# The RG-LRU's projections moved in between the units of attention, and the probabilities scaled on VectorE

### What is the reference?

```python
def mixer(l, x):
    h = rms_norm(x, norm1_g[l])
    lru_x, lru_gate, q, kc, vc, ksl, vsl, kwn, vwn, gates = split(h @ w_in[l])   # 512, 512, 512, 6 of 128, 24
    # recurrent half, width 512
    xc = causal_conv4(lru_x) + conv_b
    r = sigmoid(blockdiag(wa) xc + ba);  i = sigmoid(blockdiag(wx) xc + bx)
    log_a = -8 * r * softplus(-lam);     a = exp(log_a)
    u = sqrt(-expm1(2 * log_a)) * (i * xc)
    y_lru = gelu(lru_gate) * scan(h_t = a_t * h_(t-1) + u_t)
    # attention half: 8 heads in 2 groups, head width 64, gated sum of three branches
    # compressed keys (15 blocks of 32), selected keys (all blocks at this length), window keys (all)
    o = g0 * softmax(q kc + bias) vc + g1 * softmax(q ks + bias) vs + g2 * softmax(q kw + bias) vw
    mix = [rms_norm(y_lru), rms_norm(o)]
    return x + mix @ w_out[l]
# layer 0 then has a dense SwiGLU of width 2816, layer 1 a mixture of 8 experts, top 2
```

### Which lines change?

The order of a mixer is turned round. The first three weight pieces are now compressed and selected keys, q, and window keys with gates; the recurrent half's x part is projected as the fifth piece (three quarters ahead of the first score or just at it, the last quarter after it), and all of the recurrent gate's projection, both block-diagonal gates, the convolution and ScalarE's tanh, exp and square root of the recurrence stand between the units. The ring has 8 pieces for a mixer. The product of probabilities and gate over sum goes from GpSimd to VectorE. The compressed scores are made for both groups at once over a block-diagonal key tile (8 products for 32), their weights transposed in 4 transposes for 16. The attention half's share of the output projection now comes first, from a tile of its own, one part of it in unit 6, and the recurrent half's share comes last.

```diff
@@ GpSimd
-                pool.wait_ge(S["decay_ready"], 4 * L)
-                link(pool.tensor_scalar(tt, aa, 1.0, None, ALU.add))
+                gelu_start(0)
                 pool.wait_ge(S["i_tanh"], 4 * L)
                 link(pool.tensor_scalar(ii, ii, 1.0, 0.5, ALU.add, ALU.mult))
                 link(pool.tensor_tensor(ii, ii, xc, ALU.mult))
+                pool.wait_ge(S["decay_ready"], 4 * L)
+                link(pool.tensor_scalar(tt, aa, 1.0, None, ALU.add))
                 link(pool.tensor_tensor(ii, ii, tt, ALU.mult))
                 pool.wait_ge(S["sqrt_t"], L)
                 pool.tensor_tensor(ii, ii, rr, ALU.mult).then_inc(S["mult_ready"], 1)
-                def normal(i):
-                    pool.wait_ge(S["share_ready"], UN * l + i + 1)
...
-                    pool.tensor_tensor(s, s, d.to_broadcast([P, 4, W]), ALU.mult).then_inc(S["p_ready"], 1)
...
+                gelu_start(1)
+                gelu_end(0)
+                gelu_end(1)
                 pool.wait_ge(S["scan_ready"], 4 * L)
                 link(pool.tensor_tensor(xc, gT, tt, ALU.mult))
                 pool.tensor_tensor(tt, xc, xc, ALU.mult).then_inc(S["ysq_ready"], 1)
@@ ScalarE, between the units
                 for i in range(UN):
                     turned(i)
...
+                        gate_copied(0)
                     if i == 2:
-                        act.wait_ge(S["gelu_in"], L)
-                        act.activation(rr, rr, ACT.Tanh, scale=0.7978845608028654).then_inc(S["gelu_th"], 1)
+                        gate_tanh(0, "rgate_done", rr, "r_tanh")
...
+                            act.activation(aa[:, m, :], rr[:, m, :], ACT.Exp, scale=nsp4[:, c:c + 1], bias=nsp4[:, c:c + 1])\
+                                .then_inc(S["decay_ready"], 1)
                     if i == 3:
-                        for c in range(4):
-                            weights_turned(c)
+                        gate_tanh(1, "igate_done", ii, "i_tanh")
...
+                            act.activation(rr[:, m, :], rr[:, m, :], ACT.Tanh, scale=sp2[:, c:c + 1], bias=sp2[:, c:c + 1])\
+                                .then_inc(S["rr_tanh"], 1)
                     if i == 4:
+                        gelu_tanh(0)
                         att_out(0)
                     if i == 5:
...
+                        gate_copied(1)
+                        act.wait_ge(S["rr_tanh"], 4 * L)
+                        act.activation(rr, rr, ACT.Sqrt).then_inc(S["sqrt_t"], 1)
                         att_root(0)
...
                 att_out(1)
+                gelu_tanh(1)
                 att_root(1)
+                act.wait_ge(S["ysq_ready"], L)
+                for m in range(NC_LRU):
+                    act.activation(mixT[:, m, :], xc[:, m, :], ACT.Copy, ...
@@ VectorE
-                    dve.tensor_tensor(d2, d2, gates, ALU.mult).then_inc(S["share_ready"], 1)
+                    link(dve.tensor_tensor(d2, d2, gates, ALU.mult))
+                    s = sS[:, i % 3, 0:4 * W].rearrange("p (n w) -> p n w", n=4)
+                    dve.tensor_tensor(s, s, d.rearrange("p (n a) -> p n a", a=1).to_broadcast([P, 4, W]), ALU.mult)\
+                       .then_inc(S["p_ready"], 1)
...
                 scores(0)
...
+                conv(0)
+                scores(1)
...
                     if i == 0:
+                        conv(1)
+                    if i == 1:
                         dve.wait_ge(S["cs_done"], L)
...
+                dve.wait_ge(S["mult_ready"], L)
+                for m in range(NC_LRU):
+                    dve.tensor_tensor_scan(tt[:, m, :], aa[:, m, :], ii[:, m, :], 0.0, ALU.mult, ALU.add)\
+                       .then_inc(S["scan_ready"], 1)
@@ TensorE
                 score(0)
-                lru_project(p0 + 4, 1, 3).then_inc(S["lrug_done"], 1)
+                lru_project(p0 + 4, 5, 3).then_inc(S["lrux_done"], 1)
...
                 score(1)
...
+                wait_piece(pe, p0 + 5)
+                lru_project(p0 + 5, 1, 0)
...
                 for i in range(UN):
                     turn(i)
                     if i >= 1:
                         values(i - 1)
                     if i + 2 < UN:
                         score(i + 2)
+                    if i == 0:
+                        lru_project(p0 + 5, 1, 1).then_inc(S["lrug_done"], 1)
+                    if i == 2:
...
+                        for half in range(2):
+                            lru_gate(0, half, "rgate_done")
                     if i == 3:
+                        for half in range(2):
+                            pe.wait_ge(S["r_tanh"], 4 * l + 2 * half + 2)
+                            lru_gate(1, half, "igate_done")
                         pe.wait_ge(S["cp_ready"], L)
...
+                        weights_turn()
                     if i == 4:
+                        pe.wait_ge(S["i_tanh"], 4 * L)
+                        lru_project(p0 + 5, 1, 2)
...
                         compressed_values(0)
                     if i == 5:
+                        lru_project(p0 + 5, 1, 3).then_inc(S["lrug_done"], 1)
                         out_sum(0)
...
-                        out_part(0, 0, 0)
                     if i == 6:
-                        out_part(0, 0, 1)
-                    if i == 7:
-                        pe.wait_ge(S["x_lru"], 4 * l + 1)
-                        out_part(0, 1, 0)
+                        wait_piece(pe, p0 + 6)
+                        out_part(0, 0, 0)
                 values(UN - 1)
                 compressed_values(1)
+                pe.wait_ge(S["gate_ready"], 2 * L)
+                out_part(0, 0, 1)
                 out_sum(1)
                 for c in range(2):
+                    out_part(0, 1, c)
+                pe.wait_ge(S["ysq_ready"], L)
+                pe.wait_ge(S["mroot"], 3 * l + 2)
...
+                last.then_inc(S["lsum_done"], 1)
+                pe.wait_ge(S["ymix_ready"], 4 * L)
+                wait_piece(pe, p0 + 7)
+                for c in range(2):
+                    out_part(1, 0, c)
+                for c in range(2):
+                    pe.wait_ge(S["x_att"], 4 * l + 1 + c)
                     out_part(1, 1, c)
```

More of the change, by code:

```diff
@@ L676, in _ @@
                 norm_turned(2 * l, R_G1 + 8 * l)
[L678 to L681, removed]
                 act.wait_ge(S["kc_done"], L)
                 act.activation(kcraw, bank[0][:, :].rearrange("p (t d) -> p t d", t=NT), ACT.Copy).then_inc(S["kc_raw"], 1)
+                act.wait_ge(S["ks_done"], L)
+                ks = bank[2][:, :].rearrange("p (t d) -> p t d", t=NT)
+                act.activation(sqk[:, :, 0, :], ks[:, :, 0:P], ACT.Square).then_inc(S["k_sq"], 1)
+                act.activation(vv[:, :, 0, :], ks[:, :, P:2 * P], ACT.Copy).then_inc(S["v_ready"], 1)
                 for t in range(NT):
@@ L688, in _ @@
                 act.activation(rmsq, rmsq, ACT.Sqrt, scale=1.0 / HD, bias=cEPS[:, :]).then_inc(S["q_root"], 1)
[L690 to L720, removed]
                 for t in range(NT):
@@ L737, in _, with lru_copied, gate_tanh, gelu_tanh @@
                             .then_inc(S["bias_ready"], 1)
+                def lru_copied(half):
+                    act.wait_ge(S["lrux_done"], 2 * l + half + 1)
+                    act.activation(xpad[:, 2 * half:2 * half + 2, 3:3 + SEQ], bank[4 + half][:, :].rearrange("p (a b) -> p a b", a=2),
+                                   ACT.Copy).then_inc(S["lrux_ready"], 1)
+                def gate_tanh(w, done, dst, ready):
+                    for half in range(2):
+                        act.wait_ge(S[done], 2 * l + half + 1)
+                        for m in (2 * half, 2 * half + 1):
+                            act.activation(dst[:, m, :], bank[(5, 1)[half]][:, (m % 2) * SEQ:(m % 2 + 1) * SEQ], ACT.Tanh,
+                                           scale=0.5, bias=hba[:, w, l * NC_LRU + m:l * NC_LRU + m + 1]).then_inc(S[ready], 1)
                 def gate_copied(half):
                     act.wait_ge(S["lrug_done"], 2 * l + half + 1)
-                    act.activation(gT[:, 2 * half:2 * half + 2, :], bank[(5, 1)[half]][:, :].rearrange("p (a b) -> p a b", a=2), ACT.Copy)\
+                    act.activation(gT[:, 2 * half:2 * half + 2, :], bank[1][:, :].rearrange("p (a b) -> p a b", a=2), ACT.Copy)\
                         .then_inc(S["gate_ready"], 1)
-                gate_copied(0)
+                def gelu_tanh(half):
+                    act.wait_ge(S["gelu_in"], 2 * l + half + 1)
+                    m = slice(2 * half, 2 * half + 2)
+                    act.activation(gsc[:, m, :], gsc[:, m, :], ACT.Tanh, scale=0.7978845608028654).then_inc(S["gelu_th"], 1)
+                for b in range(2):
+                    act.wait_ge(S["qT_done"], 2 * l + b + 1)
+                    act.activation(qT[:, 2 * b:2 * b + 2, :], bank[6 + b][:, :].rearrange("p (a b) -> p a b", a=2), ACT.Copy,
+                                   scale=q8[:, l:l + 1]).then_inc(S["qT_ready"], 1)
```

(123 more changed lines are left out.)

244 lines of the change are left out of this document (105 added, 139 removed).

### What did one profiled run look like?

How to read it: one execution, slowest core, us unless ns; L and a number is a source line. 1 busy time by engine, 2 the same in 40 slices (tenths; PEclk the granted TensorE clock), 3 DMA queues, 4 the chain that set the end, 5 groups by cost and what they waited for, 6 DMA issues and landing times.

```text
span 1339.7 us, 18985 instructions
## 1 busy us (share of the span) xinstructions
PE 1260.3 (94%) x6562; PEld 1034.0 (77%) x6562; DVE 927.0 (69%) x1300; ACT 840.6 (63%) x1157; POOL 157.0 (12%) x130
## 2 busy tenths in 40 slices
PE   5997989999979979599999999999999999999996
PEld 4765569999967864478888888888888888888885
DVE  1226246555432361579999899899899999998995
ACT  3245335444421551268788788888878887987884
POOL 2035200000000360201020010110110110200100
PEclk9998989999979979689999999999999999999998
DMA  8442144555424503469999999999999999999993
GB/s 294 135 126 94 34 164 163 181 185 184 158 108 126 152 38 121 162 242 359 377 377 387 375 375 382 362 381 386 365 385 383 370 387 369 383 386 363 368 390 101
DMA packets 118237, 357.63 MB, mean 267 GB/s; under 512 B 5361, under 2 KB 28073, under 8 KB 118196
## 3 DMA queue, kind: packets, MB, share of 16 engines
q1 hardware_dynamic: 113088, 346.24, 69.3%
q0 software_dynamic: 3072, 10.55, 3.0%
q10 hardware_dynamic: 2036, 0.29, 0.1%
HBM read 350.76 MB, written 6.30 MB: 267 GB/s over the span
## 4 chain that ended last, share of the span: by engine, by line
issue 54%; PE 34%; POOL 5%; DVE 3%; ACT 3%; ACTq 1%; DMA 0%; POOLq 0%; DVEq 0%
PE bank L1365 5%; PE bank L1530 5%; PE bank L1621 4%; PE bank L1371 4%; PE bank L1607 3%; PE bank L1608 3%; PE bank L1611 3%; POOL stamp L574 2%; POOL out_dram L600 1%; PE bank L1470 1%; PE bank L1495 1%; PE bank L1483 1%; DVE arena L1053 1%; ACT arena L756 1%; POOL arena L544 1%
## 5 line engine op out<-in xcount | busy, mean ns | idle before, releaser
L1249 DVE TENSOR_TENSOR wl<-ring,wh 128x1024 fp32r<-128x1024 f32 (+2 forms) x576 | 633.8, 1132 | 64.0 <-ACT wh L861 43.9
L861 ACT ACTIVATE wh<-ring 128x1024 fp32r<-128x1024 f32 (+2 forms) x576 | 559.6, 988 | 135.0 <-PE bank L1675 130.6
L1670 PE MATMUL bank<-wh,xgh 128*128 128x512 f32 (+1 forms) x768 | 228.9, 379 | 5.2 <-DVE xgl L1256 5.2
L1672 PE MATMUL bank<-wh,xgl 128*128 128x512 f32 (+1 forms) x768 | 224.8, 374 | 0.0
L1675 PE MATMUL bank<-wl,xgh 128*128 128x512 f32 (+1 forms) x768 | 224.6, 374 | 0.0
L1670 PEld LDWEIGHTS bank<-wh,xgh 128*128 128x128 f32 x768 | 134.6, 189 | 29.2 <-DVE xgl L1256 5.6
L1672 PEld LDWEIGHTS bank<-wh,xgl 128*128 128x128 f32 x768 | 136.0, 189 | 26.9
L1675 PEld LDWEIGHTS bank<-wl,xgh 128*128 128x128 f32 x768 | 135.6, 189 | 26.6
L1169 DVE TENSOR_TENSOR wl<-ring,wh 128x1024 fp32r<-128x1024 f32 x66 | 80.2, 1224 | 68.5 <-ACT wh L829 68.5
L829 ACT ACTIVATE wh<-ring 128x1024 fp32r<-128x1024 f32 x66 | 69.2, 1058 | 75.7 <-PE bank L1611 56.0
L1670 PE MATMUL bank<-wh,ehidTh 128*128 128x512 f32 x352 | 113.4, 396 | 0.0
(11 more groups left out here) (284 smaller groups left out, 1393.8 us busy)
## 6 DMA issues: line engine op xcount, KB each, us to landing
ring<-in_moe_w_gate_dram SPq DMA_DIRECT2D x32, 2048.0 KB, 9.1
ring<-in_moe_w_up_dram SPq DMA_DIRECT2D x32, 2048.0 KB, 9.6
ring<-in_moe_w_down_dram SPq DMA_DIRECT2D x32, 2048.0 KB, 9.8
ring<-in_moe_w_gate_dram SPq DMA_DIRECT2D x16, 1536.0 KB, 7.4
ring<-in_moe_w_up_dram SPq DMA_DIRECT2D x16, 1536.0 KB, 9.3
ring<-in_moe_w_down_dram SPq DMA_DIRECT2D x8, 3072.0 KB, 12.7
ring<-in_ffn_w_gate_dram SPq DMA_DIRECT2D x11, 1024.0 KB, 5.4
ring<-in_ffn_w_up_dram SPq DMA_DIRECT2D x11, 1024.0 KB, 8.3
```

The costliest lines, as they stand in the source:

```text
L861: act.activation(unit_in(wh, u), unit_source(u), ACT.Copy).then_inc(S["wh_ready"], 1)
L1249: dve.tensor_tensor(unit_in(wl, u), unit_source(u), unit_in(wh, u).bitcast(F32), ALU.subtract)\
L1670: mm(b[:, 0:hi - lo], high, h[:, lo:hi], start=first, stop=False, skip_group_check=True)
L1672: mm(b[:, 0:hi - lo], low, h[:, lo:hi], start=False, stop=False, skip_group_check=True)
```

### What were the times without the change?

| what | value |
|---|---|
| median of 3 runs (lowest, highest) | 1342.28 us (1340.6, 1342.7) |
| the profiled execution, and its span | 1341.54 us, 1339.7 us |
| busy over the span: PE, DVE, ACT, POOL | 94%, 69%, 63%, 12% |
| layer 1's mixer: first projection starts | 394.83 us |
| its first score | 460.27 us |
| its first transposes of probabilities | 470.12 us |
| attention share of its output projection begins to end | 520.64 to 538.91 us |
| PE busy, granted clock, 470 to 490 us | 16.14 us, 0.74 |
| PE busy, granted clock, 490 to 510 us | 17.65 us, 0.74 |
| GpSimd, one 128x1024 product in the recurrence | 2.35 us |
| VectorE, one step of the convolution, 128x256 | 0.476 us |

### What happened to the run time?

Faster: a run takes 2.6% less time than it did.

The kernel after takes 1307.01 us (median of 4 runs, 1306.26 to 1308.91) against 1341.97 us, a ratio of 0.9743 with a 95% interval of 0.9726 to 0.976: 35 us faster, where 14 were forecast and 1311 to 1343 us was the range. The profiled execution has a span of 1304.2 us.

What follows compares the result with a forecast made beforehand. TensorE was taken to bound ahead of the first score and after the last unit, a chain round the engines in the units. Terms -17 + 2 - 1.5 + 9.5 = -7 us a layer, -14 for two: 1328 us, range 1311 to 1343.

Steps and rivals of the forecast that it cites:

- the units: Attention units of each layer: about 8 us more TensorE work fits the chain's gaps; 49 us against 50.5, -1.5 us.
- Ahead of the first score: TensorE before each mixer's first score: four projection column groups (13.8 us) and two gates (1.73 us each) leave, about -17 us.
- The other part of this step: In the units, the product the transposes waited for costs VectorE about 1.13 us where GpSimd took 1.90 us.
- The 8 us of added work: In the units, TensorE gets about 8 us more than it had, into a chain with more than that in gaps.
- First transposes: Before the first transposes of probabilities, VectorE's half convolution, 8 steps of 0.48 us, partly hidden behind TensorE: back 2 us.
- Tail: After the last unit: 7 output projection parts for 5, 3.5 us each, plus 2.3 us sums of squares; back 9 to 10 us.
- The way it could have been slower: Late recurrence becomes the longest chain; TensorE idles before last output parts, 8 to 10 us a layer, 1348 us; slower 0.10.

### Why the forecast had the side right and the size wrong

The change put attention first in each mixer, moved four of the recurrent half's eight projections and its block-diagonal gates from ahead of the first score to behind it, where one stood, most of them between the eight units, and moved the product of probabilities and gate over sum from GpSimd to VectorE. It was forecast to take 1328 us and took 1307.01 us, 14 us foreseen and 35 us measured (ratio 0.9743, interval 0.9726 to 0.976).

**The main cause.** TensorE's work ahead of the first score was moved into attention units in which TensorE used to wait or ran at a lower clock, and there it cost almost nothing, because it filled the waits and kept the clock up. Ahead of the first score each layer lost 17.3 us of projections and gates, and with what came on top, told below, 23.5 us in layer 0 and 19.5 us in layer 1. The units took in 3.9 us more work than they had and still went from 50.0 and 50.5 us to 41.6 us. Against this stand 2.2 us more ahead of the first transposes and 8.6 us more behind the last unit, where two parts of the output projection and the recurrent half's sums of squares went.

In the profile before, layer 1's units had a granted clock of 0.75 and 0.84 in their two halves, between TensorE's full and half level of 2.4 and 1.2 GHz; after, 1.00 in both. By TensorE's rows about 9.3 us of layer 1's units were lost to the lower clock and 6.1 us to idling (7.7 and 7.3 us in layer 0); after, almost nothing and 2.8 us. Two kinds of run show that it is so and not only looks so. In the old kernel, 22 us of products that nobody reads, put in the gaps, made the kernel faster, 1334.7 us against 1340.48 (ratio 0.995, interval 0.9933 to 0.9967), with the first units' clock at 1.00. In the new kernel, cutting about 18 us of the moved projections out of the units gained only 3.6 us, and let the clock fall to 0.92 in the first units. That second kernel also says how much is theirs: without those projections TensorE lost 8.1 and 9.7 us in the two layers' units to idling and the clock, so they account for about half of the fall from 15 to 2.8 us. The rest came with other parts of the new order (the gates in the units, the scan and the sums of squares at their end or behind it, the compressed branch's fewer transposes), and which of them isn't shown.

The Trainium skill, page "TensorE: Matmul & The Clock Gate", section "HAM oscillation — how this bites in real kernels", describes a loop in which waits of about 3 to 5 us for data, between short bursts of products, drop TensorE to half rate again and again. Here shorter waits, for other engines, went with the same: in layer 1 before, 8 transposes took 1.97 us behind a wait of 0.84 us and 1.82 us behind one of 2.30 us, and 1.09 us with no wait ahead.

**The step that failed: the units.** The forecast put them at 49 us against 50.5, by adding 8 us of work to a chain "with more than that in gaps". TensorE's gaps there were 6.1 us in layer 1 and 7.3 us in layer 0, less than that; what made the room was the clock, which the forecast named as a fact (0.74 from 470 to 510 us) and then gave no price, though the trace before had one: the same block of transposes at 1.97 and at 1.09 us. Measured were 41.6 us. That is 7 us in each layer, 14 of the 21 us missed. The other part of this step, 1.90 us of GpSimd's product against 1.13 us on VectorE (it took 1.22 us), was worth nothing: with the product back on GpSimd the new kernel takes 1305.69 us, and with it on VectorE the old one takes 1344.18 us (ratio 1.0016, interval 1.0005 to 1.0027). In the old order VectorE was then busy 21.16 of 24.51 us in the first units, and the wait moved to it. The 8 us of added work was too much by half as well. The recurrent half's sums of squares (1.84 us after) left the units, and the compressed branch has fewer transposes (4 in 0.60 us where 16 took 2.1 us); 3.9 us remain. Its scores gained nothing: they are 8 products for 16, not for 32 (16 and 32 instructions), and take 1.97 us for 1.86.

**Ahead of the first score: mechanism right, term too small.** The 17 us of moved work were as priced. On top came, in layer 0, 4.3 us at the products that reverse the bias rows: the block took 7.9 us before (2.7 us of it waiting for ScalarE, the stretch at a clock of 0.79) and 3.6 us after. Putting the block back at its old place in the new order cost only about 1 us in the trace and nothing that the timing can tell (1308.45 us), so most of it is the emptier ScalarE ahead of it and not its place. Another 1.5 to 2.1 us in each layer is the first 64 instructions of projection, 15.64 and 16.10 us before, 14.08 and 14.05 us after. That isn't the order: in layer 0 the old order with 14.6 us of products that nobody reads has 14.08 us there, and the new order with the projections cut has 16.24 us; in layer 1 the old order with the product on VectorE has 14.05 us. It is the clock of single executions.

**First transposes: the size hit, by another way.** Half a convolution on VectorE ahead of the first product of probabilities was put at 2 us, and the stretch grew by 2.2. But TensorE shows no wait ahead of the first transposes after the change, where it waited 2.20 us for GpSimd before. What grew is its own work, one projection more (3.6 us), less 1.5 us of waiting. VectorE's product was ready 0.2 us before TensorE was, so the convolution would have set nearly the same time; that the number fits is in part luck.

```profile
427.25 3.72 PE L1376 MATMUL bank<-hT,ring 128*128 128x256 f32 x16
430.83 1.97 PE L1546 MATMUL bank<-arena 128*128 128x32 f32 x16
432.64 1.07 PE L1479 MATMUL bank<-ident,arena 128*128 128x128 f32 x8
```

**Tail: right.** Seven output parts for five behind the last unit, with the sums of squares, were put at 9 to 10 us and cost 8.6; GpSimd's last steps end in time, TensorE shows no wait there.

**The way it could have been slower did not come.** The recurrence, started late, was to become the longest chain and leave TensorE idle before the last output parts. ScalarE's part of it does hold TensorE up in the units, by 1.68 and 0.63 us, but the last output parts follow without a gap (13.98 us for four, 3.5 us each).

**A small loss that was not forecast.** The stretch from the last norm's transposes to the first expert product is 1.9 us longer. All of it lies at the router's products (32 instructions):

```profile
547.56 4.91 PE L1631 MATMUL bank<-rw,hT 128*128 128x8 f32 x32 [1.06 <-DVE hT L946]
```

before, and after:

```profile
509.89 6.97 PE L1638 MATMUL bank<-rw,hT 128*128 128x8 f32 x32 [1.06 <-DVE hT L944]
```

The granted clock of that stretch was 0.67 and is 0.50. It isn't the change: the old order with the product on VectorE has 6.96 us there too. Behind it, the wait for the gathered rows is 7.52 us for 5.11, but from the products that select the rows to the first expert product it is 13.31 us for 13.30, so this longer wait costs nothing.

### What carries over to other kernels?

Where TensorE waits in short gaps, look at the granted clock of that stretch and at one block that appears there with two durations: the difference times the count is a price of its own, beside the idle time. Work that must be done anyway is worth moving into such gaps: in the old kernel 22 us of it cost less than nothing, and in the new one, with the gaps nearly full, about 18 us of it cost 3.6 us. Moving one step of a chain to an engine that is faster at it gained nothing in either order here: in the old one that engine was already the busy one, and in the new one TensorE had other work meanwhile. Where a stretch comes out as forecast, see in the trace which engine set it before calling the step right.

### What was not expected of the hardware?

- Products that nobody reads made a kernel faster: 14.6 us of them by 4 us, 22 us of them by 5.8 us.
- VectorE's product of 128x4 took 628 ns on average in the old order and 174 ns in the new kernel. With the product of probabilities put back on GpSimd in the new order it took 357 ns. With it on VectorE in the old order it still took 562 ns, so GpSimd's product of probabilities isn't all of it. The scan of 128x256 went the other way: 668 ns before, 1272 ns after, where it now runs beside GpSimd's last steps. Both read two operands from SBUF. The Trainium skill, page "SBUF — State Buffer", has in its section "Who interferes with whom" that a VectorE instruction with two SBUF inputs contends with a GpSimd instruction that reads SBUF, over a shared pair of ports that works as an exclusive lock. These durations agree with it, but no run here takes GpSimd's work away alone. TensorE shows no wait for either after the change.
- In the old order with filler the output part behind 24 instructions of one-column products (the sums of squares, 2.9 us) ran at a clock of 0.68 (5.38 us for 3.70), with no wait ahead of it in the trace. Behind 16 of them (1.84 us) in the new kernel the output parts ran at full clock (13.98 us for four). That such products lower the clock as a wait does is a guess that no run tests.
